# Three split stages instead of four, and two more landing slots, in a weight-streaming decoder layer on eight cores

## The chip, the cores and the metric

The kernel runs on the eight cores of one Trainium2 chip, as one program per core with no exchange between them. The time is the device time of the slowest core, in microseconds. Each core computes 64 of the 512 output tokens and reads nearly all weights itself. The engines are called PE (matrix products), ACT (ScalarE), DVE (VectorE) and SP (SyncE, which here only issues DMAs).

## The reference, cut to what matters

```python
def hybrid_mixer(x, ...):
    h = x @ w_in                     # split into c_q (512), c_kv (256), k_r (64), gate_b, gate_c, x_c (1024 each)
    q = rms_norm(c_q, q_norm_g) @ w_uq         # 8 heads of 128 + 64, the 64 rotated
    kv = rms_norm(c_kv, kv_norm_g) @ w_ukv     # 8 heads of 128 key + 128 value
    attn_out = causal_block_attention(q_full, k_full, v)
    conv_out = gate_b * causal_dwconv(gate_c * x_c, conv_w)
    return concat([attn_out, conv_out]) @ w_out
def conv_ffn(x, ...):
    gu = causal_dwconv(x @ w_gate_up, ffn_conv_w)      # 2048 -> 2 x 5632, three taps
    return (silu(gu[:5632]) * gu[5632:]) @ w_down
x = layer_norm(ALPHA * x + hybrid_mixer(x), ln1_g, ln1_b)
x = layer_norm(ALPHA * x + conv_ffn(x), ln2_g, ln2_b)
```

Everything is float32.

## The kernel before, in words

The weights are cut into **stages** of 128 x 2048 numbers (1 MB). In order they are: eight of keys (`kv0` to `kv7`, the input tokens with the key columns), four of query latents (`q0` to `q3`), the first four mixer stages (`mx0` to `mx3`), three of the query up-projection (`uq0` to `uq2`), mixer stages `mx4` to `mx23`, sixteen of the output projection (`out0` to `out15`), and then the feed-forward part in eleven chunks of eight stages of gate and up weights and four of down weights. The down stages of a chunk follow the gate and up stages of the next one, and the last four chunks' down stages come at the end.

A stage goes through three steps on three engines. A DMA lands it in a **raw slot**. Float32 is multiplied as the sum of a rounded high part and a low rest, so ACT rounds the raw stage into `wh` (L391) and DVE subtracts it to give `wl` (L396). PE then does its products with both (L536, and L833 for the down stages). Two rings limit how far each step runs ahead. `raw` has `RAW` slots, and `MORE` = 2 slots are added (`raw_more`) once the attention's room is free: the fourteenth output stage is the first to use them. A load waits until DVE has made the low part of the stage that held its slot. `wh` and `wl` have `SPLIT` stages; `split_high(s)` waits until PE has finished stage s - SPLIT. Two stages of raw weights are used unsplit (`uk` and `uv`, of the absorbed keys and values); their slots come free with the semaphores `qa_done` and `ov_done`.

The order on each engine is written by hand. In PE's loops `attention(j)` puts a piece of the attention behind mixer stage j. ACT and DVE run `mixer(j)` ahead of `after(stage)`, which splits the stage SPLIT further on. So what stands ahead of a split in these queues delays it. SP issues all loads in stage order, so one load that waits holds all later ones. The first load into `raw_more` waits for `ov_done`, which PE gives when the attention's values have been projected (L676, behind `out0`).

Four pieces belong to the edits. `cq` is the product of the query latents, copied out of the accumulator by ACT (L894 before); PE turns it (L583) and DVE and ACT scale and split it before the up-projection. The sums of squares of the keys are rooted for their norm (L888). `qat` are the absorbed queries, copied by ACT (L960) and DVE (L1263) after `qa_done`; PE's first block of scores (L642) waits for both copies. The last split stages ahead of the first layer norm are made before it, the others in it, between its steps (`after(S_OUT + 13)` and so on).

Of the kernel before, what the change touches and what calls it, by code (L numbers as in the profile page):

```python
# [17 lines left out]
ACT = mybir.ActivationFunctionType  # L18
# [14 lines left out]
Q_RANK = 512  # L33
# [13 lines left out]
ROWS = OWN + BACK  # L47
# [19 lines left out]
Q_MAX = max(b - a for a, b in zip(Q_CUT, Q_CUT[1:]))  # L67


RAW = 12  # L70
MORE = 2
EARLY = 2
LATE = 5
LAST_DOWNS = 4
PIECED = 3
SPLIT = 4
WARM_LN = 10
STAGE = 2048
SPREAD_FROM = 4
# [2 lines left out]
S_Q = S_KV + 8  # L82
# [105 lines left out]
def hybrid_layer(nc, consts, masks, vectors, positions, x_rows, x_kv, w_q, w_uq, w_uk, w_uv,  # L188
                 w_mix, w_out, w_gate_up, w_down, kv_gain, ln2_g, ln2_b, out):
    with ExitStack() as ctx:  # L190
# [23 lines left out]
        with ExitStack() as mixer_only:  # L214
# [11 lines left out]
            q_sq = mx_sb("q_sq", [ROWS, 3])  # L226
# [5 lines left out]
            qat = mx_sb("qat", [P, KVT, Q_ALL])  # L232
# [61 lines left out]
        qn, cq, b_tok = res[:, 0:HEADS * NOPE], res[:, HEADS * NOPE:HEADS * NOPE + Q_RANK], res[:, 1536:2048]  # L294
        squares = ct[:].rearrange("p r n -> p (r n)")
        kr_b = turns_lo[:, 0:TT, :]

        def bank(b):
            return psum[:, b, :]


        B_ACC = [0, 1]
# [553 lines left out]
        def _(act):  # L856
            def after(s):

                split_high(s + SPLIT)
# [21 lines left out]
            for t in range(TT):  # L881
# [2 lines left out]
            act.copy(kr, psum[:, B_KV[0]:B_KV[0] + TT, KV_RANK:KV_WIDE]).then_inc(kr_moved, 1)  # L884
            act.wait_ge(kvg_spread, 1)
            act.copy(kvg[:], bank(B_TURN)[:, 0:KV_RANK]).then_inc(kvg_moved, 1)
            act.wait_ge(kv_squared, TT)
            act.activation(kv_sq[:, 1, :], kv_sq[:, 0, :], ACT.Sqrt, bias=eps[:, 1:2],  # L888
                           scale=1.0 / KV_RANK).then_inc(kv_root, 1)
            after(S_Q + 2)  # L890


            act.wait_ge(stage_used, S_Q + 4)
            act.copy(cq, bank(B_ACC[0])[0:ROWS, :]).then_inc(cq_moved, 1)  # L894
            after(S_Q + 3)
            act.wait_ge(cq_moved, 1)
            act.activation(squares[0:ROWS, 0:Q_RANK], cq, ACT.Square, accum_out=q_sq[:, 0:1]).then_inc(q_squared, 1)
            act.wait_ge(q_squared, 1)
            act.activation(q_sq[:, 1:2], q_sq[:, 0:1], ACT.Sqrt, bias=eps[0:ROWS, 1:2],
                           scale=1.0 / Q_RANK).then_inc(q_root, 1)  # L900
# [37 lines left out]
            def mixer(j):  # L938
                if j == 2:
                    act.wait_ge(angle_step, N_ANGLE)  # L940
                    act.activation(cosines[:], turns, ACT.Sin)
                    act.activation(sines[:], ang, ACT.Sin).then_inc(cs_ready, 1)
                if j == 4:
                    act.wait_ge(c_turned, 1)
                    act.copy(krt[:], bank(B_KRT)[0:ROPE, :]).then_inc(ct_moved, 1)
                    act.copy(ct[:, 0, :], bank(B_CT[0])).then_inc(ct_moved, 1)
                if j == 1:
                    act.wait_ge(cq_gained, 1)
                    act.copy(cqh[:], cqt[:]).then_inc(cq_hi, 1)
                if j == 5:  # L950
                    act.wait_ge(q_turned, 1)
                    for n in range(2):
                        act.copy(qnt[:, n * 4 * ROWS:(n + 1) * 4 * ROWS],
                                 bank(B_QNT[n])[:, 0:4 * ROWS]).then_inc(qnt_moved, 1)
                if j == 7:
                    causal_mask()
                if j == 8:
                    act.wait_ge(qa_done, 1)
                    for n in range(2):
                        act.copy(qat[:, 0, n * 4 * ROWS:(n + 1) * 4 * ROWS],  # L960
                                 bank(B_QA[0][n])[:, 0:4 * ROWS]).then_inc(qat_moved, 1)
                if j in (11, 13, 15, 17, 19):
                    soft_max((j - 11) // 2)
                if j in (13, 15, 17, 19, 21):
                    move_probs((j - 13) // 2)
                if j in (3, 15):

                    act.wait_ge(cs_ready, 1)
                    if j == 15:
                        act.wait_ge(g_ready, 1)  # L970
                    act.wait_ge(stage_used, mix_stage(j) + 1)
                    act.copy(c_tok, bank(B_ACC[1])[0:XROWS, :]).then_inc(c_moved, 1)
                if j in (11, 23):

                    if j == 23:
                        act.wait_ge(b_turned, 1)
                    act.wait_ge(stage_used, mix_stage(j) + 1)
                    act.copy(b_tok, bank(B_ACC[j == 23])[0:ROWS, :]).then_inc(b_moved, 1)
                if j in (15, 27):
                    high_of_conv((j - 15) // 12)  # L980
                if j == 25:
                    act.wait_ge(ov_done, 1)
                    for n in range(2):
                        act.copy(mixh[:, 4 * n:4 * n + 4, :], bank(B_OV[n])[:, 0:4 * ROWS].rearrange(
                            "p (h n) -> p h n", n=ROWS)).then_inc(ov_hi, 1)
# [98 lines left out]
        def _(dve):  # L1084
            def after(s):
                split_low(s + SPLIT)
# [151 lines left out]
            def mixer(j):  # L1238
                if j == 2:
                    latent_keys()  # L1240
                if j == 3:
                    rotated_keys()
                if j == 4:
                    dve.wait_ge(c_turned, 1)
                    dve.tensor_copy(ct[:, 1, :], bank(B_CT[1])).then_inc(ct1_moved, 1)
                if j == 0:

                    dve.wait_ge(vec_landed, 16)
                    dve.wait_ge(cq_turned, 1)
                    dve.tensor_tensor(cqt[:], bank(B_CQT)[:, 0:QT * ROWS].rearrange("p (k n) -> p k n", n=ROWS),  # L1250
                                      over(vec[:, V_QG:V_QG + QT], QT, ROWS), ALU.mult).then_inc(cq_gained, 1)
                if j == 1:
                    dve.wait_ge(cq_hi, 1)
                    dve.tensor_tensor(cql[:], cqt[:], cqh[:].bitcast(F32), ALU.subtract).then_inc(cq_lo, 1)
                if j == 6:
                    dve.wait_ge(q_turned, 1)
                    for n in range(2):
                        dve.tensor_copy(qrt[:, n * 4 * ROWS:(n + 1) * 4 * ROWS],
                                        bank(B_QRT[n])[0:ROPE, 0:4 * ROWS]).then_inc(qrt_moved, 1)
                if j == 8:  # L1260
                    dve.wait_ge(qa_done, 1)
                    for n in range(2):
                        dve.tensor_copy(qat[:, 1, n * 4 * ROWS:(n + 1) * 4 * ROWS],  # L1263
                                        bank(B_QA[1][n])[:, 0:4 * ROWS]).then_inc(qat1_moved, 1)
                if j in (10, 12, 14, 16, 18):
                    maximum((j - 10) // 2)
                if j in (11, 13, 15, 17, 19):
                    normalise((j - 11) // 2)
                if j in (15, 17, 19, 21, 23):
                    move_values((j - 15) // 2)  # L1270
                if j in (7, 19):

                    half = (j - 7) // 12
                    dve.wait_ge(c_moved, half + 1)
                    dve.wait_ge(stage_used, mix_stage(j) + 1)
                    if half == 1:
                        dve.wait_ge(g_turned, 1)
                    dve.scalar_tensor_tensor(g_tok, bank(B_ACC[1 - half])[0:XROWS, :], keep_row[0:XROWS], c_tok, ALU.mult,
                                             ALU.mult).then_inc(g_ready, 1)
                if j in (10, 22):  # L1280
                    short_conv((j - 10) // 12)
                if j in (14, 26):
                    gate_conv((j - 14) // 12)
                if j in (15, 27):
                    low_of_conv((j - 15) // 12)
                if j == 25:
                    for n in range(2):
                        dve.wait_ge(ov_hi, n + 1)
                        dve.tensor_tensor(mixl[:, 4 * n:4 * n + 4, :], bank(B_OV[n])[:, 0:4 * ROWS].rearrange(
                            "p (h n) -> p h n", n=ROWS), mixh[:, 4 * n:4 * n + 4, :].bitcast(F32),  # L1290
                            ALU.subtract).then_inc(ov_lo, 1)
                if j >= 36:

                    n = j - 36
                    cols = slice(n * 512, (n + 1) * 512)
                    dve.wait_ge(rows_landed, 16)
                    dve.wait_ge(stage_used, mix_stage(j) + 1)
                    dve.scalar_tensor_tensor(res[:, cols], res[:, cols], ALPHA, bank(B_OUT[n])[0:ROWS, :],
                                             ALU.mult, ALU.add).then_inc(summed, 1)
                    dve.wait_ge(summed, n + 1)  # L1300
                    dve.bn_stats(stat[0:ROWS, n, :], res[:, cols]).then_inc(stats_taken, 1)
# [276 lines left out]
```

## Time and profile before

| what | value |
|---|---|
| time, median of 3 runs (lowest, highest) | 643.85 us (608.83, 643.93) |
| the profiled execution | 608.45 us |
| its span on the slowest core, core 4 | 606.7 us (all cores 601.1 to 606.7) |
| busy: PE, DVE, ACT | 559.6, 517.5, 410.2 us |
| moved by DMA | 198.59 MB, mean 327 GB/s |
| mean granted clock of the cores | 0.980 to 0.997 of 2.4 GHz |

The span runs from the first to the last instruction of a core, and 1.75 us of the execution's time lies around it. Busy times overlap, and matmuls are pipelined, so a busy PE isn't a PE at its peak. How fast the DMA moves over the span, and which engine ended the wait of which, say more than the sums.

### The profile page before, as it was taken

The numbers are of one execution on the slowest core, as the hardware profiler recorded it, in microseconds if no ns is written. First come the engines' busy times: TensorE is split into PE (matmuls) and PEld (weight loads), VectorE is DVE, ScalarE is ACT, GpSimd is POOL, SyncE is SP. The second block draws the span as 40 slices with busy tenths as digits, with TensorE's granted clock in tenths as the row PEclk, the third lists the DMA queues.
The fourth block names the chain that finished last, engine by engine and source line by source line (L and its number), as shares of the span: only waits on it lengthen the run. The fifth ranks groups of instructions, "written<-read, shape, count | busy, mean of one in ns | idle before, by whom it ended". The sixth has DMA issues, their size and how long they took to land.

```text
span 606.7 us, 6576 instructions; the slowest of 8 cores (601.1 to 606.7 us)
## 1 busy us (share of the span) xinstructions
PE 559.6 (92%) x2575; PEld 357.9 (59%) x2575; DVE 517.5 (85%) x473; ACT 410.2 (68%) x342; POOL 0.2 (0%) x4
## 2 busy tenths in 40 slices
PE   5998998999999989999999999999898998989783
PEld 5975674566765646665666566655544555546452
DVE  3897978766778889999988999997888878989887
ACT  4669866555557777777667777766666666666683
POOL 0000000000000000000000000000000000000000
PEclk9999999999999989999999999999999898998997
DMA  8999999999979999999999999999999999999991
GB/s 251 321 337 348 345 331 343 335 342 349 335 256 331 341 349 346 346 327 340 345 345 344 342 325 342 348 340 346 344 329 341 344 343 342 337 338 340 345 295 44
DMA packets 30015, 198.59 MB, mean 327 GB/s; under 512 B 3467, under 2 KB 4252, under 8 KB 7134
## 3 DMA queue, kind: packets, MB, share of 16 engines
q1 hardware_dynamic: 29696, 197.91, 96.3%
q8 instruction: 20, 0.33, 0.2%
q10 hardware_dynamic: 288, 0.26, 0.1%
q14 instruction: 11, 0.09, 0.0%
HBM read 197.64 MB, written 0.52 MB: 327 GB/s over the span
## 4 chain that ended last, share of the span: by engine, by line
DMA 40%; PE 34%; DVE 18%; ACT 5%; issue 1%; SPq 0%; DVEq 0%; ACTq 0%
PE psum L536 26%; DMA raw<-in_w_down 22%; DVE wl L396 14%; DMA raw<-in_w_gate_up 11%; DMA raw<-in_w_mix 5%; ACT wh L391 4%; DMA raw<-in_x_kv 2%; PE psum L666 1%; PE psum L642 1%; PE psum L833 1%; DVE y L1385 1%; PE psum L643 1%; DVE y_tap L1382 1%; PE psum L846 1%; PE psum L676 1%
## 5 line engine op out<-in xcount | busy, mean ns | idle before, releaser
L396 DVE TENSOR_TENSOR wl<-raw,wh 128x2048 fp32r<-128x2048 f32 (+3 forms) x180 | 375.5, 2103 | 72.2 <-ACT wh L391 71.3
L391 ACT CAST wh<-raw 128x2048 fp32r<-128x2048 f32 (+3 forms) x180 | 314.3, 1761 | 136.1 <-PE psum L536 50.3
L536 PE MATMUL psum<-wh,x1h 128*66 128x512 f32 x352 | 141.5, 402 | 5.8 <-DVE wl L396 3.9
L536 PE MATMUL psum<-wl,x1h 128*66 128x512 f32 x352 | 140.3, 399 | 0.0
L536 PE MATMUL psum<-wh,x1l 128*66 128x512 f32 x352 | 139.6, 397 | 0.0
L833 PE MATMUL psum<-wh,acts 128*128 128x512 f32 x172 | 71.9, 418 | 8.8 <-DVE wl L396 8.8
L536 PEld LDWEIGHTS psum<-wh,x1h 128*66 128x66 f32 x352 | 48.8, 139 | 46.4 <-DVE wl L396 9.2
L833 PE MATMUL psum<-wl,acts 128*128 128x512 f32 x172 | 68.9, 401 | 0.0
L536 PEld LDWEIGHTS psum<-wh,x1l 128*66 128x66 f32 x352 | 48.7, 138 | 34.1 <-issue 1.6
L536 PEld LDWEIGHTS psum<-wl,x1h 128*66 128x66 f32 x352 | 48.8, 139 | 30.2 <-issue 1.6
L536 PE MATMUL psum<-wh,xth 128*66 128x512 f32 (+1 forms) x160 | 63.5, 397 | 0.0
L536 PE MATMUL psum<-wh,xtl 128*66 128x512 f32 (+1 forms) x160 | 63.0, 394 | 0.0
L536 PE MATMUL psum<-wl,xth 128*66 128x512 f32 (+1 forms) x160 | 63.0, 394 | 0.0
L396 DVE TENSOR_TENSOR wl<-raw_more,wh 128x2048 fp32r<-128x2048 f32 x20 | 45.6, 2288 | 5.0 <-ACT wh L391 4.9
L833 PEld LDWEIGHTS psum<-wh,acts 128*128 128x128 f32 x172 | 32.9, 191 | 22.9 <-DVE wl L396 11.5
L391 ACT CAST wh<-raw_more 128x2048 fp32r<-128x2048 f32 x20 | 37.9, 1904 | 12.3 <-DMA raw_more<-in_w_gate_up 6.7
L833 PEld LDWEIGHTS psum<-wl,acts 128*128 128x128 f32 x172 | 33.0, 192 | 6.7
L536 PEld LDWEIGHTS psum<-wh,xtl 128*66 128x66 f32 (+1 forms) x160 | 21.9, 137 | 14.9
L536 PEld LDWEIGHTS psum<-wl,xth 128*66 128x66 f32 (+1 forms) x160 | 22.0, 137 | 13.8
L536 PEld LDWEIGHTS psum<-wh,xth 128*66 128x66 f32 (+1 forms) x160 | 22.0, 137 | 13.8 <-issue 0.3
L565 PE MATMUL psum<-wh 128*128 128x320 f32 x64 | 20.6, 323 | 7.9 <-DVE wl L396 7.9
L565 PE MATMUL psum<-wl,wh 128*128 128x320 f32 x64 | 20.3, 317 | 0.0
(180 smaller groups left out, 399.1 us busy)
## 6 DMA issues: line engine op xcount, KB each, us to landing
raw<-in_w_gate_up SPq DMA_DIRECT2D x76, 1024.0 KB, 29.9
raw<-in_w_down SPq DMA_DIRECT2D x35, 1024.0 KB, 32.4
raw<-in_w_mix SPq DMA_DIRECT2D x24, 1024.0 KB, 31.9
raw<-in_w_out SPq DMA_DIRECT2D x14, 1024.0 KB, 21.6
raw_more<-in_w_gate_up SPq DMA_DIRECT2D x12, 1024.0 KB, 32.4
raw_more<-in_w_down SPq DMA_DIRECT2D x6, 1024.0 KB, 31.3
raw<-in_x_kv SPq DMA_DIRECT2D x6, 832.0 KB, 15.1
raw<-in_w_q SPq DMA_DIRECT2D x4, 1024.0 KB, 24.4
```

What stands on the lines that cost most here:

```text
L391: nc.scalar.copy(wh[:, s % SPLIT, a:b], raw_of(s)[:, a:b]).then_inc(split_hi, 1)
L396: nc.vector.tensor_tensor(wl[:, s % SPLIT, a:b], raw_of(s)[:, a:b], wh[:, s % SPLIT, a:b].bitcast(F32), ALU.subtract).then_inc(split_lo, 1)
L536: ins = pe.matmul(dst, v(k), w[:, k, :], start=(first and k == 0 and q == 0), stop=(last_ and k == 3 and q == 2))
L565: last = pe.matmul(bank(B_KV[t])[:, 0:KV_WIDE], v[:, k, tok], w[:, k, SEQ:KV_UNIT], start=(s == S_KV and k == 0 and q == 0), stop=(s == S_ ...
L642: pe.matmul(dst, qat[:, r, q], ct[:, r, :], start=(r == 0), stop=False)
L643: pe.matmul(dst, qrt[:, q], krt[:], start=False, stop=False)
L666: last = pe.matmul(bank(B_PV[b % 2])[:, r * Q_MAX:r * Q_MAX + n], ctok[:, t, r * P:(r + 1) * P], pt[:, t, 0:n], start=(t == 0), stop=(t == ...
L676: last = pe.matmul(bank(B_OV[h // 4])[:, (h % 4) * ROWS:(h % 4 + 1) * ROWS], uv[:, r, h * VDIM:(h + 1) * VDIM], oct_[:, r, h * ROWS:(h + 1 ...
L833: last = pe.matmul(bank(B_DOWN[n]), acts[:, c % LAST_DOWNS, k, :], w[:, k, :], start=(c == 0 and k == 0 and q == 0), stop=(c == last_into( ...
L846: last = pe.matmul(bank(B_DOWN[n])[0:OWN, k * P:(k + 1) * P], x1t[:, 4 * n + k, BACK:ROWS], scaled_ident, start=False, stop=False)
L1382: dve.tensor_tensor(dst, gu[:, :, k:k + OWN], w, ALU.mult).then_inc(counted, 1)
L1385: dve.tensor_tensor(y[:, side], y[:, side], y_tap[:, side, part], ALU.add).then_inc(counted if part == 0 else ready, 1)
```

## The change

Five edits in one program: `RAW` goes from 12 to 14, so that the ring has fourteen slots in the mixer and sixteen after it; `SPLIT` goes from 4 to 3; ACT copies `cq` ahead of the key norm's root and of a split, and roots later; ACT copies its half of `qat` in step 7, behind the mask, instead of step 8; DVE copies its half in step 7 instead of 8.

```diff
-RAW = 12
+RAW = 14
-SPLIT = 4
+SPLIT = 3
...
             act.copy(kvg[:], bank(B_TURN)[:, 0:KV_RANK]).then_inc(kvg_moved, 1)
+            act.wait_ge(stage_used, S_Q + 4)
+            act.copy(cq, bank(B_ACC[0])[0:ROWS, :]).then_inc(cq_moved, 1)
+            after(S_Q + 2)
+            act.wait_ge(cq_moved, 1)
+            act.activation(squares[0:ROWS, 0:Q_RANK], cq, ACT.Square, accum_out=q_sq[:, 0:1]).then_inc(q_squared, 1)
+            after(S_Q + 3)
             act.wait_ge(kv_squared, TT)
             act.activation(kv_sq[:, 1, :], kv_sq[:, 0, :], ACT.Sqrt, bias=eps[:, 1:2],
                            scale=1.0 / KV_RANK).then_inc(kv_root, 1)
-            after(S_Q + 2)
-            act.wait_ge(stage_used, S_Q + 4)
-            act.copy(cq, bank(B_ACC[0])[0:ROWS, :]).then_inc(cq_moved, 1)
-            after(S_Q + 3)
-            act.wait_ge(cq_moved, 1)
-            act.activation(squares[0:ROWS, 0:Q_RANK], cq, ACT.Square, accum_out=q_sq[:, 0:1]).then_inc(q_squared, 1)
...
                 if j == 7:
                     causal_mask()
-                if j == 8:
                     act.wait_ge(qa_done, 1)
...
-                if j == 8:
+                if j == 7:
                     dve.wait_ge(qa_done, 1)
                     for n in range(2):
                         dve.tensor_copy(qat[:, 1, n * 4 * ROWS:(n + 1) * 4 * ROWS],
```

On ACT, behind the query stages: the squares of the keys (`ct,kv_sq`), two copies, the root, `cq` (written into `res`) and the splits (`wh<-raw`). Before:

```order
L391 CAST wh<-raw 128x2048 x6
L882 ACTIVATE ct,kv_sq<-psum 128x256 x4
L884 COPY turned<-psum 128x256
L886 COPY kvg<-psum 128x256
L888 ACT_TABLE_LOAD
L888 ACTIVATE kv_sq<-kv_sq,eps 128x4
L391 CAST wh<-raw 128x2048
L894 COPY res<-psum 66x512
L391 CAST wh<-raw 128x2048
L897 ACTIVATE ct,q_sq<-res 66x512
L899 ACTIVATE q_sq<-q_sq,eps 66x1
```

and now:

```order
L391 CAST wh<-raw 128x2048 x5
L882 ACTIVATE ct,kv_sq<-psum 128x256 x4
L884 COPY turned<-psum 128x256
L886 COPY kvg<-psum 128x256
L888 COPY res<-psum 66x512
L391 CAST wh<-raw 128x2048
L891 ACTIVATE ct,q_sq<-res 66x512
L391 CAST wh<-raw 128x2048
L894 ACT_TABLE_LOAD
L894 ACTIVATE kv_sq<-kv_sq,eps 128x4
L897 ACTIVATE q_sq<-q_sq,eps 66x1
```

One split fewer stands ahead of the squares, `cq` is copied straight behind `kvg`, and the table load with its two roots stands behind two splits instead of ahead of them.

On DVE, around mixer steps 6 to 10: `qrt` are the rotated queries, `angles<-psum,const,angles` the gated convolution input, `soft` the first maximum, which follows the first scores. Before:

```order
L1258 COPY qrt<-psum 64x264 x2
L396 TENSOR_TENSOR wl<-raw,wh 128x2048
L1278 SCALAR_TENSOR_TENSOR angles<-psum,const,angles 68x512
L396 TENSOR_TENSOR wl<-raw,wh 128x2048
L1263 COPY qat<-psum 128x264 x2
L396 TENSOR_TENSOR wl<-raw,wh 128x2048 x2
L1189 TENSOR_REDUCE soft<-psum 106x1
```

and now:

```order
L1255 COPY qrt<-psum 64x264 x2
L396 TENSOR_TENSOR wl<-raw,wh 128x2048
L1270 SCALAR_TENSOR_TENSOR angles<-psum,const,angles 68x512
L1275 COPY qat<-psum 128x264 x2
L396 TENSOR_TENSOR wl<-raw,wh 128x2048 x3
L1186 TENSOR_REDUCE soft<-psum 106x1
```

The copy of `qat` stands ahead of one split more. The rows of the other splits are the same in number and place all through the program, but each now belongs to a stage one earlier than before, since `after(s)` splits s + 3. So the last split ahead of the first layer norm is that of `out15` instead of the first gate stage, and the three inside the norm are the first three gate stages.

## Rows read from the trace of the kernel before

**Rows 1.** The page's slices: GB/s in 40 equal slices of the span, and the DMA's totals.

```profile
GB/s 251 321 337 348 345 331 343 335 342 349 335 256 331 341 349 346 346 327 340 345 345 344 342 325 342 348 340 346 344 329 341 344 343 342 337 338 340 345 295 44
DMA packets 30015, 198.59 MB, mean 327 GB/s; under 512 B 3467, under 2 KB 4252, under 8 KB 7134
```

**Rows 2.** The chain that ended last, in the mixer: start us, us, what.

```profile
54.41 0.46 PE psum L583 x4
54.87 16.64 PE psum L536 x72
...
93.94 1.90 issue
95.85 1.94 PE psum L642 x4
...
171.55 38.95 PE psum L536 x168
```

**Rows 3.** SP's queue: start us, us until the last of its issues, what, count.

```profile
124.57 34.71 SPq L479 DMA_DIRECT2D raw<-in_w_out  x8
168.54 0.80 SPq L479 DMA_DIRECT2D raw_more<-in_w_out  x2
...
171.93 23.82 SPq L479 DMA_DIRECT2D raw<-in_w_gate_up  x11
```

**Rows 4.** Busy time by stretch; the last three columns are PE's clock, the DMA's share, GB/s.

```profile
165.00:170.00 5.00, 5.00 (x40) 4.33 (x40) 4.94 (x4) 2.56 (x3) 0.00 (x0) 1.00 0.56 205
170.00:175.00 5.00, 5.00 (x26) 3.10 (x25) 1.73 (x1) 2.56 (x2) 0.00 (x0) 1.00 0.77 259
175.00:180.00 5.00, 5.00 (x24) 2.91 (x22) 4.48 (x5) 3.55 (x4) 0.00 (x0) 1.00 1.02 315
180.00:185.00 5.00, 5.00 (x23) 2.95 (x22) 3.65 (x2) 4.97 (x4) 0.00 (x0) 1.00 0.95 279
```

**Rows 5.** ACT's instructions around the copy of the query latents (L894).

```profile
50.49 1.28 ACT L888 ACT_TABLE_LOAD   x1
51.78 0.30 ACT L888 ACTIVATE kv_sq<-kv_sq,eps 128x4 f32<-128x4 f32 x1
51.99 1.88 ACT L391 CAST wh<-raw 128x2048 fp32r<-128x2048 f32 x1
53.78 0.57 ACT L894 COPY res<-psum 66x512 f32<-66x512 f32 x1
```

**Rows 6.** DVE's instructions: the low part of `uq1`, the latent keys, its half of `qat`.

```profile
61.50 2.29 DVE L396 TENSOR_TENSOR wl<-raw,wh 128x2048 fp32r<-128x2048 f32 x1
...
64.00 1.66 DVE L1156 SCALAR_TENSOR_TENSOR ctok<-psum,kv_sq,kvg 128x256 f32<-128x256 f32 x4
...
94.98 0.77 DVE L1263 COPY qat<-psum 128x264 f32<-128x264 f32 x2
```

**Rows 7.** The chain that ended last, from the first layer norm on.

```profile
217.00 2.20 DVE wl L396
...
295.00 1.86 PE psum L833 x8
...
297.12 1.02 PE psum L846 x8
...
337.28 0.33 DVE y L1382
...
337.98 0.43 DVE y L1385
...
353.24 32.71 DMA raw<-in_w_down
...
581.62 11.92 DVE wl L396 x17
```

**Rows 8.** Busy time (PE, PEld, DVE, ACT) in two stretches of twelve feed-forward stages each.

```profile
307.30:337.60 30.30, 30.30 (x138) 19.70 (x138) 26.87 (x19) 23.29 (x16) 0.00 (x0) 1.00 1.00 343
...
402.70:439.70 37.00, 32.64 (x139) 19.29 (x139) 31.82 (x26) 24.71 (x18) 0.00 (x0) 1.00 1.00 344
```

More of the change, by code:

```diff
@@ L1259, in mixer @@
                                         bank(B_QRT[n])[0:ROPE, 0:4 * ROWS]).then_inc(qrt_moved, 1)
-                if j == 8:
[L1261 to L1264, printed above, removed]
                 if j in (10, 12, 14, 16, 18):
@@ L1279, in mixer @@
                                              ALU.mult).then_inc(g_ready, 1)
+                if j == 7:
+                    dve.wait_ge(qa_done, 1)
+                    for n in range(2):
+                        dve.tensor_copy(qat[:, 1, n * 4 * ROWS:(n + 1) * 4 * ROWS],
+                                        bank(B_QA[1][n])[:, 0:4 * ROWS]).then_inc(qat1_moved, 1)
                 if j in (10, 22):
```

## Prediction, made before the changed kernel ran

> **What bounds the kernel now.** I began with the page's slices, to see whether any resource is full through the span. The DMA is: 325 to 349 GB/s in nearly every slice, with dips in the first two, in the twelfth (256) and at the end [rows 1]. At 343 GB/s, the rate of a quiet feed-forward stretch [rows 8], 198.59 MB take 579 us of a span of 606.7; the rest is start, the dip and the tail. Next I read the chain that ended last in order of time, to see who sets the pace where. From 54 to 210 us it runs through PE, with one hole of 1.9 us ahead of the first scores [rows 2]; then through the layer norm and DVE; from 353 us through loads that wait out their turn in a full queue, 32.7 us each [rows 7]. So PE and DVE work off a backlog after the mixer, and from 353 us on stages are used as they land. Then SP's queue, for what held the DMA in the dip: eight loads are out by 159.3 us, the next goes at 168.54, when the attention's values are done, and eleven gate loads trail from 171.93 to 195.8 [rows 3]. The stretches show the price: 205, 259, 315 and 279 GB/s from 165 to 185 us [rows 4]. Against 343 that is 343 x 20 less 1058 x 5, so 1570 KB or 4.6 us.
>
> The end is therefore the moment at which `raw_more` opens, plus the rest of the weights at the DMA's pace, plus a tail. An edit counts if it moves that moment, fills the dip, or makes the engines slower than the DMA for so long that they are still behind at the end.
>
> **Query latents sooner.** ACT copied `cq` at 53.78 behind a table load of 1.28, a root of 0.30 and a split of 1.88 [rows 5]. Now it waits only for the last query stage on PE, some 49.7 us: I count back from 54.4, less a first mixer stage of 2.77 (72 products in 16.64 us are six stages, [rows 2]) and a wait of 2 us. So it is done at 50.3 and PE can turn it behind `mx0`, at 52.3 instead of 54.41. But the next stage, `mx1`, must be split, and with three split stages and the new order ACT reaches it only at 50.2: 1.9 for the high part, 2.3 for the low [rows 5, 6], ready at 54.4, where PE started it at 54.87 before. The gain is 0.2 to 0.4 us, not two; I take 0.2.
>
> **One split less ahead, 55 to 75 us.** Here ACT and DVE carry the norms and rotations among the splits, and each of these now stands ahead of a split that PE needs one stage sooner. I walk the queues with 1.9, 2.3 and 2.77 per stage. The table load and both roots now stand ahead of `mx3`'s split: its low part ends at 60.5, PE wants it at 60.0. The latent keys (1.66, and a reciprocal, [rows 6]) stand ahead of `uq1` instead of `uq2`: low part from 64.9 to 67.2, PE wants it at 66.1. The rotated keys (four operations on DVE, 1.2 by the sizes of its other rows) stand ahead of `uq2`: 70.6, where PE wants it at 70.0. PE ends the up-projection 2.1 us later than before. From there its stages have attention between them and the splits are ahead. Bounds: 0, if the waits overlap with stages that weren't needed yet, and 3.5, if each is paid by itself. I take +2.1.
>
> **Absorbed queries sooner.** The hole of 1.90 us ahead of the scores [rows 2] ends with DVE's half of `qat`, at 94.98 for 0.77 [rows 6]; that copy stood behind two splits that wait for landings. Now both copies stand straight behind `qa_done`. With PE 2.1 us later that comes at 90.5, the copies end at 91.5, and PE is at the scores at 95.9: no wait. The gain is the hole, -1.9. The price is that DVE and ACT now wait for `qa_done` ahead of the split of `mx10`, which ends at 95.3, while PE wants it only behind the scores, near 99. That cover is 4 us. So the scores begin at 95.9 where they began at 95.85, and everything behind them up to `ov_done` stays: sum -0.2 + 2.1 - 1.9 = 0.0, bounds -2.3 and +1.5.
>
> **Two more slots.** They let SP issue further ahead, but not move bytes while the DMA is full. In the dip, SP waits for `ov_done`, and no slot helps. What deeper slots can give is the time after it: gate loads are handed out as slots come free [rows 3], and the last two stretches lose 92 GB/s x 5 us, 460 KB or 1.3 us [rows 4]. One of the two slots goes to the split ring, since DVE frees a slot one stage later where PE sets the pace. So about one load more is out from 175 us on. Bounds 0 and -2.5 (the 1.3, and a third of what 165 to 175 us lose, if earlier issues keep the queue deeper ahead of the hole). I take -0.5.
>
> **The layer norm.** Before, the first gate stage was split ahead of the norm; now its low part is the first of the three inside it, the split at 217.00 for 2.20 [rows 7]. PE starts the first gate stage at 219.2 instead of 217, and stays 2.4 us later. Cost: 2.4 us on PE. Cover: the backlog doesn't hold the DMA, as in this kernel, where chain and DMA part from 217 to 353 us at 325 GB/s or more per slice [rows 1]. If the cover is gone it is paid in full, which is part of the next point.
>
> **Three split stages in the feed-forward part.** Twelve stages take PE 30.3 us when it doesn't wait, DVE up to 31.8 [rows 8]; the DMA brings them in 12 x 1.049 MB / 343 GB/s = 36.7. With three split stages, stage s + 3 is split between PE's end of s and its start, so within two of PE's stages. The split takes 1.9 + 2.3 = 4.2. Two gate stages give 5.5: 1.3 to spare. Two down stages give 3.7 (1.86 each, [rows 7]): 0.5 short, and there DVE also has the convolution (0.33 a product, 0.43 a sum, [rows 7]; 1.1 and 0.8 in pieces, and the gating). Walking one chunk through, PE waits 1.3, 0.3, 1.5 and 0.6 us around the down stages: 30.3 + 3.8 = 34.1 per twelve stages. That is slower than before and still faster than the DMA. Does the backlog go? From PE's first gate stage at 219.2, half a chunk and its slow start reach 243; then one chunk with two convolutions 34.5, one with the residual added (1.02 a stage, [rows 7]) 35.2, five at 34.1, and three of eight stages, which DVE's 22 us of work and the spare 1.3 keep at 23.0. The last down stages begin at 552, and fifteen of them at 2.3 end at 587. The low parts ended at 581.62 + 11.92 = 593.5, as the bytes landed [rows 7]. So 6 us remain, and the cost is nothing. Bounds: 0, and 7 us for each microsecond by which a chunk exceeds 35.
>
> The Trainium skill's page Perfetto Trace Analysis, section Optimization Strategy, holds that the same gap repeating on the engine that should be saturated can mean too few buffers for the next tile. That speaks against this edit: by it PE's waits of 3.8 us a chunk would be added to the kernel, seven times, so 27 us. The trace says otherwise as long as the DMA is the full one: in the second stretch of the two PE already idles 4.4 of 37.0 us [rows 8], and the span doesn't feel it.
>
> **The sum.** 608.45 of the profiled execution, + 0.0 for the mixer, - 0.5 for the dip, 0 for the norm and the feed-forward part: 608.0. That execution agrees with the lowest run shown, 608.83; the median, 643.85, is 5.8% above it, and nothing in this trace is of an execution that took so long. I forecast for executions like the one profiled.
>
> **The rivals.**
> *The mixer gains.* If the waits between 55 and 75 us don't come (ACT and DVE were idle now and then there), the hole of 1.9 and the 0.2 are left as gain, `ov_done` comes 2.1 us sooner, and the dip loses what I gave it at most: 608.45 - 2.1 - 1.2 = 605.2. For it: stages there wait for landings, too, and landings don't move. Against it: the keys' and rotations' work has no other place in DVE's queue.
> *Three stages are too few.* The feed-forward part falls behind the DMA and ends by PE and DVE. It decides from 35.0 us per chunk, 0.9 over my count; at 36 the end is 7 us later, 615; at 37 it is 14 later, 622. For it: my count has only 6 us to spare in 330, and DVE's 31.8 leaves little. Against it: DVE has five idle microseconds in each 36.7. This is the way to a slower kernel. The Trainium skill's page named above speaks for it.
> *The slots do nothing.* The loads wait longer in the queue and land when they did, the dip included: 608.5. For it: 32.7 us from issue to landing are already ten loads [rows 7].
>
> **How the numbers follow.** The forecast gets 0.55 (own range 606.5 to 610), the idle slots 0.16, the gaining mixer 0.12, the short split ring 0.17, of which 0.05 beyond 2%. The first two are hardly to be told apart in time. The range goes from 604.5, under the gaining mixer, to 614, most of the short ring: 2 in 10 or less are left out. A change under 2% of 608, 12 us, can't be told from none with this measurement. Faster by that would need the DMA to move faster, which no edit does: even without any dip it is 4.6 us. So 0.02 faster, 0.06 slower, 0.92 within.
>
> **What would show it.** In the changed kernel's profile: `cq` copied near 50 us, but PE's first product behind it no sooner than 54; waits of PE for `wl` between 60 and 72 us; no hole ahead of the first scores, which start within 1 us of 95.9; the first `raw_more` load within 1.5 us of 168.5 and the twelfth slice still low; the first gate product near 219; PE's waits for `wl` around the down stages, near 27 us in all; the chain going over to the DMA later than 353 us, near the end. Wrong would be: a chain that never returns to the DMA, a DMA share under 1 between 220 and 590 us, or scores that start 2 us from where they did.

## Result and the profile after

The changed kernel takes 616.80 us (median of four runs, 616.69 to 617.01). The runs of before that it is compared with took 608.83 and 610.24; two further ones, 643.85 and 643.93, were disturbed; such runs are left out of every comparison and count below, though many of them have cores with a low clock too, in kernels with idle products as in the others. The ratio is 1.0107, interval 1.0083 to 1.0132: 1% slower, inside the 2% that had the chance of 0.92, but above the predicted range's 614.

The first view is the list of cores of the profiled execution: span, and mean granted clock of PE.

```profile
core: us from the first to the last instruction, mean granted TensorE clock
core 0: 615.2 us, clock 0.940
core 1: 615.2 us, clock 0.936
core 2: 614.5 us, clock 0.937
core 3: 614.5 us, clock 0.940
core 4: 608.4 us, clock 0.991
core 5: 603.0 us, clock 0.989
core 6: 614.5 us, clock 0.941
core 7: 614.9 us, clock 0.940
```

Two kinds of core stand here. Cores 4 and 5 end at or below 608.4, which with 1.8 us around the span is 610.2, against the 608.0 forecast. The other six end at 614.5 to 615.2 with a clock of 0.94. In the four runs 18 of 32 core-runs are of this second kind (median 614.7; the others 607.9), at least two in each run, and always in neighbouring pairs; in one run it was cores 0 and 1 alone. One such pair is enough to set the time.

The page's slices are of core 1, one of the six: the granted clock in tenths and GB/s, each slice 15.4 us.

```profile
PEclk9998999999999978888888888999999999999997
GB/s 254 334 340 333 349 336 338 340 341 343 307 266 345 341 346 340 350 327 345 330 346 347 345 324 337 344 342 344 340 330 338 338 338 347 337 335 341 323 178 34
```

Until the thirty-eighth slice the DMA is about as full as in [rows 1]. What is new is the run of 8s in the clock. The stretches of core 0 show it from near (the last three columns are clock, DMA share, GB/s):

```profile
215.00:220.00 5.00, 0.72 (x5) 0.41 (x3) 4.11 (x8) 2.81 (x10) 0.00 (x0) 0.74 1.02 341
220.00:225.00 5.00, 5.00 (x15) 2.78 (x14) 4.57 (x7) 2.60 (x5) 0.00 (x0) 0.58 1.01 349
...
230.00:235.00 5.00, 5.00 (x20) 2.94 (x19) 3.90 (x2) 3.25 (x3) 0.00 (x0) 0.81 1.01 346
385.00:390.00 5.00, 4.99 (x22) 3.76 (x20) 3.30 (x2) 4.46 (x4) 0.00 (x0) 0.81 1.00 356
...
395.00:400.00 5.00, 4.36 (x16) 2.04 (x17) 4.93 (x7) 2.63 (x4) 0.00 (x0) 1.00 0.97 336
...
585.00:590.00 5.00, 4.79 (x19) 3.07 (x18) 5.00 (x3) 3.91 (x3) 0.00 (x0) 1.00 0.92 242
590.00:595.00 5.00, 4.92 (x20) 3.60 (x20) 5.00 (x7) 4.76 (x9) 0.00 (x0) 1.00 0.61 183
```

PE rests in the layer norm (0.72 of 5 us busy), its clock falls from 2.4 to 1.2 GHz (0.50, from 217.4 to 224.2 us in the records), returns to 1.00 for 3 us, and from 227.3 to 390.8 it is 0.81. All eight cores have the stretch at 0.50; the six also have the one at 0.81. At the end DVE and PE are full while the DMA runs dry: the last bytes have landed and the stages are still being worked off.

What that does to a chunk is read from the chain. On core 4, which kept its clock (start us, us, what):

```profile
350.54 11.28 PE psum L536 x48
...
384.49 11.36 PE psum L536 x48
...
418.52 11.36 PE psum L536 x48
...
477.02 32.96 DMA raw<-in_w_gate_up
...
583.36 11.93 DVE wl L396 x17
```

and on core 0:

```profile
349.73 1.80 ACT wh L391
...
386.44 1.80 ACT wh L391
...
433.52 11.28 PE psum L536 x48
...
467.47 11.36 PE psum L536 x48
...
581.30 20.64 DVE wl L396 x21
```

At 1.00 the same row comes back after 33.95 and 34.03 us, where 34.1 was forecast, and the chain goes over to the DMA at 477.02. At 0.81 it comes back after 36.71 us, the pace of the DMA (36.7), so the backlog isn't worked off. PE starts the first gate stage of the ninth chunk at 498.1 on core 0, against 483.1 on core 4 (forecast 483.2). The chain of core 0 never returns to the DMA, and the last low parts end at 601.94 against 595.29. Of 15 us lost, 8.3 were cover and 6.7 reach the end.

The mixer came out as the sum said. The chain of core 4 there, the core of [rows 2], to which it answers:

```profile
73.91 0.87 PE psum L602 x8
...
96.30 1.72 PE psum L642 x4
...
171.76 38.95 PE psum L536 x168
```

The hole ahead of the first scores is gone, the scores start 0.45 us from where they did, and the long row of output stages 0.21 us. SP's first loads into an added slot go at 168.8 on core 4 (count, shortest, median and longest ns, first and last start), against 168.54 in [rows 3]:

```profile
L479 SPq DMA_DIRECT2D raw_more<-in_w_out x2: 327/380/432, 168.8 to 169.1; - x2
```

### The profile page after: what moved, and what is told of

Same layout as the page of the kernel before. It is cut to its first block, busy times and chain, and to the rows that moved or that the text cites. A ratio compares the mean times of both kernels' runs of the same rounds, so it can differ in the third digit from the quotient of the medians.

```text
span 615.2 us, 6577 instructions; the slowest of 8 cores (603.0 to 615.2 us)
## 1 busy us (share of the span) xinstructions
PE 577.6 (94%) x2575; PEld 370.3 (60%) x2575; DVE 518.1 (84%) x473; ACT 409.4 (67%) x342; POOL 0.2 (0%) x4
## 4 chain that ended last, share of the span: by engine, by line
PE 71%; DVE 20%; ACT 4%; DMA 2%; issue 1%; SPq 0%; DVEq 0%; ACTq 0%
PE psum L536 60%; DVE wl L396 15%; ACT wh L391 3%; DMA raw<-in_x_kv 2%; PE psum L565 2%; PE psum L833 1%; PE psum L666 1%; PE psum L642 1%; PE psum L643 1%; DVE y L1382 1%; PE psum L846 1%; DVE y_tap L1379 1%; PE psum L781 1%; PE psum L676 1%; PE psum L626 1%
## 5 line engine op out<-in xcount | busy, mean ns | idle before, releaser
L396 DVE TENSOR_TENSOR wl<-raw,wh 128x2048 fp32r<-128x2048 f32 (+3 forms) x182 | 380.4, 2107 | 78.1 <-ACT wh L391 77.1
L391 ACT CAST wh<-raw 128x2048 fp32r<-128x2048 f32 (+3 forms) x182 | 318.1, 1762 | 122.8 <-PE psum L536 96.5
L536 PE MATMUL psum<-wh,x1h 128*66 128x512 f32 x352 | 146.3, 416 | 8.9 <-DVE wl L396 8.9
L536 PE MATMUL psum<-wl,x1h 128*66 128x512 f32 x352 | 145.1, 412 | 0.0
L536 PE MATMUL psum<-wh,x1l 128*66 128x512 f32 x352 | 144.6, 411 | 0.0
L833 PE MATMUL psum<-wh,acts 128*128 128x512 f32 x172 | 74.3, 432 | 9.0 <-DVE wl L396 8.5
L536 PEld LDWEIGHTS psum<-wh,x1h 128*66 128x66 f32 x352 | 51.0, 145 | 49.8 <-issue 12.6
L536 PEld LDWEIGHTS psum<-wh,x1l 128*66 128x66 f32 x352 | 51.1, 145 | 35.5 <-issue 0.6
L536 PEld LDWEIGHTS psum<-wl,x1h 128*66 128x66 f32 x352 | 51.2, 145 | 32.0 <-issue 0.4
L833 PE MATMUL psum<-wl,acts 128*128 128x512 f32 x172 | 70.2, 408 | 0.0
L536 PE MATMUL psum<-wh,xth 128*66 128x512 f32 (+1 forms) x160 | 64.1, 401 | 1.8 <-DVE wl L396 1.8
L536 PE MATMUL psum<-wl,xth 128*66 128x512 f32 (+1 forms) x160 | 63.6, 398 | 0.0
L536 PE MATMUL psum<-wh,xtl 128*66 128x512 f32 (+1 forms) x160 | 63.6, 397 | 0.0
L833 PEld LDWEIGHTS psum<-wh,acts 128*128 128x128 f32 x172 | 34.0, 198 | 27.0 <-DVE wl L396 17.3
L396 DVE TENSOR_TENSOR wl<-raw_more,wh 128x2048 fp32r<-128x2048 f32 x18 | 41.1, 2288 | 5.8 <-ACT wh L391 5.6
L391 ACT CAST wh<-raw_more 128x2048 fp32r<-128x2048 f32 x18 | 34.3, 1904 | 9.8 <-PE psum L536 6.9
L833 PEld LDWEIGHTS psum<-wl,acts 128*128 128x128 f32 x172 | 34.2, 199 | 6.0
L536 PEld LDWEIGHTS psum<-wh,xth 128*66 128x66 f32 (+1 forms) x160 | 22.2, 139 | 16.0 <-DVE wl L396 1.9
L536 PEld LDWEIGHTS psum<-wh,xtl 128*66 128x66 f32 (+1 forms) x160 | 22.2, 139 | 15.2 <-issue 0.6
L536 PEld LDWEIGHTS psum<-wl,xth 128*66 128x66 f32 (+1 forms) x160 | 22.2, 138 | 14.1 <-issue 0.4
L565 PE MATMUL psum<-wh,wl 128*128 128x320 f32 x64 | 20.8, 324 | 0.0
```

The costliest lines, as they stand in the source:

```text
L391: nc.scalar.copy(wh[:, s % SPLIT, a:b], raw_of(s)[:, a:b]).then_inc(split_hi, 1)
L396: nc.vector.tensor_tensor(wl[:, s % SPLIT, a:b], raw_of(s)[:, a:b], wh[:, s % SPLIT, a:b].bitcast(F32), ALU.subtract).then_inc(split_lo, 1)
L536: ins = pe.matmul(dst, v(k), w[:, k, :], start=(first and k == 0 and q == 0), stop=(last_ and k == 3 and q == 2))
L565: last = pe.matmul(bank(B_KV[t])[:, 0:KV_WIDE], v[:, k, tok], w[:, k, SEQ:KV_UNIT], start=(s == S_KV and k == 0 and q == 0), stop=(s == S_ ...
L833: last = pe.matmul(bank(B_DOWN[n]), acts[:, c % LAST_DOWNS, k, :], w[:, k, :], start=(c == 0 and k == 0 and q == 0), stop=(c == last_into( ...
```

## Experiments

**Theory.** With three split stages the first gate stage's low part is made inside the norm. PE rests longer there, its clock falls, the cores start again together, and on some of them the clock is then held at 0.81 for some 160 us. Four split stages could absorb that, three can't. **Rivals:** three stages are too few at any clock; the slots do it; the moved copies do it; the clock falls by itself, whatever PE does in the norm.

In the table a core-run is one core in one compared run; "low" are those with a mean clock under 0.96, with the median of their spans. When the clock was low is known only for the profiled run of each kernel; in the others the mean stands for it. The first four experiments form one group, the next four a second on the same chip, e9 and e10 a third on another chip, and e11 and e12 a fourth on the first chip. Each group has runs of before beside it; they took 613.60, 613.85, 612.76 and 619.71 us, so only the ratios go across.

| kernel | low core-runs | their span, others | ratio to before, interval |
|---|---|---|---|
| before (first group) | 30 of 192 | 610.0, 608.8 | 1 |
| before (second) | 28 of 176 | 608.9, 608.3 | 1 |
| before (third) | 6 of 184 | 612.4, 608.4 | 1 |
| before (fourth) | 8 of 160 | 619.2, 614.8 | 1 |
| e1_edits_only | 14 of 72 | 609.5, 609.0 | 0.9999 (0.9979 to 1.0020) |
| e2_split3_raw12 | 20 of 32 | 614.7, 608.3 | 1.0052 (1.0027 to 1.0077) |
| e3_late_gate | 50 of 72 | 608.2, 608.3 | 0.9986 (0.9963 to 1.0009) |
| e4_after_warm | 0 of 40 | none, 610.0 | 1.0005 (0.9979 to 1.0031) |
| e5_after_again | 22 of 40 | 614.9, 610.7 | 1.0047 (1.0021 to 1.0073) |
| e6_before_no_warm | 52 of 64 | 609.2, 607.5 | 1.0010 (0.9987 to 1.0032) |
| e7_late_gate_warm | 0 of 72 | none, 608.2 | 0.9986 (0.9966 to 1.0005) |
| e8_after_early_gate | 30 of 48 | 613.6, 610.7 | 1.0034 (1.0015 to 1.0052) |
| e9_old_order | 26 of 72 | 613.0, 610.0 | 1.0042 (1.0024 to 1.0060) |
| e10_edits_warm | 0 of 96 | none, 610.0 | 1.0016 (0.9996 to 1.0037) |
| e11_after_warm3 | 0 of 64 | none, 615.9 | 1.0010 (0.9988 to 1.0032) |
| e12_old_order_warm3 | 0 of 80 | none, 615.5 | 0.9993 (0.9976 to 1.0010) |

**The moved copies alone.**

```diff
 (against the changed kernel)
-RAW = 14
+RAW = 12
-SPLIT = 3
+SPLIT = 4
```

> Only the moved copies (query latents, absorbed queries) and the later root, with four split stages and twelve slots. Restart theory (the changed kernel is slow because PE stands still longer in the first layer norm on every core, all cores restart together, and six of eight are then granted 0.81 of the clock for 163 us): PE restarts at 217 as before, no 0.81 stretch, scores 2 us sooner, 605 to 608.5 us. Ring theory (the 0.81 stretch, and the loss, come from three split stages or the deeper queue in the feed-forward part itself): also no 0.81 stretch. Moved-copies theory (the edits in the mixer bring it): 0.81 near 227 us and 615 to 617 us.

No change in the time, and the low clock is about as frequent as in before (14 of 72 against 30 of 192), so the copies aren't the cause. Inside, they do more than forecast: the chain of core 4 has the end of the up-projection (L602) and the first scores at

```profile
72.22 0.87 PE psum L602 x8
...
94.65 1.72 PE psum L642 x4
```

against 71.51 and 95.85 [rows 2] before. PE starts `out1` at 166.89, 1.4 us sooner than before, and the time doesn't show it.

**Three split stages without the slots.**

```diff
 (against the changed kernel)
-RAW = 14
+RAW = 12
```

> The changed kernel with twelve slots. Restart theory and ring theory by three split stages: the same clock, 0.81 on several cores from 227 us on, 615 to 619 us, since the slots have no part in it; by the backlog a stretch in which the DMA runs dry is possible and would show as a share under 1 between 240 and 400 us. Theory of the deeper queue: no 0.81 stretch and 608 to 610 us.

As slow as the changed kernel on that chip (1.0052 and 1.0047), with the same 614.7 on the low cores. The slots show no effect; the split ring is the cause, alone or through the norm.

**Four split stages, the first gate stage split inside the norm as with three.**

```diff
 (against the kernel before; the loop's last step, then inside the norm)
-                if j < 37:
+                if j < 36:
...
-            after(S_OUT + 13)
+            after(S_OUT + 12)
...
-            after(S_OUT + 14)
+            after(S_OUT + 13)
...
+            after(S_OUT + 14)
```

> The kernel before, four split stages and twelve slots, but the first gate stage is split inside the first layer norm as in the changed kernel, so PE's first gate product comes at 219.3 instead of 216.8. Restart theory: a 0.50 stretch of 6.8 us on all cores, then 0.81 on some pairs of cores for about 163 us; the four split stages may hide part of that, 608 to 616 us. Ring theory: clock at 0.98 to 1.00 after 224 us, 608 to 610 us.

This separates the two halves of the theory. The low clock comes as often as with three stages (50 of 72), with four stages and twelve slots, and costs nothing: 608.2 on low cores, 608.3 on the others. The chain of its core 4, at 0.81 from 229.3 to 390.3:

```profile
319.34 15.91 PE psum L536 x60
...
353.71 15.75 PE psum L536 x60
...
389.20 14.18 PE psum L536 x60
...
420.74 14.01 PE psum L536 x60
...
466.53 34.52 DMA raw<-in_w_gate_up
...
583.98 11.92 DVE wl L396 x17
```

At 0.81 a chunk takes 34.37 us, at 1.00 31.54. The first is under the DMA's 36.7 and the second catches up; the chain is on the DMA from 466.53. Beside e2 it is the plainest pair: on the low cores, with the same clock, four split stages end at 608.2 and three at 614.7. The two kernels also differ in the moved copies, but with four split stages these leave low cores at 609.5 (e1), and without them three still end at 613.0 (e9).

**No rest in the norm.** Eight idle products (identity by constants, into a bank that is free there) behind the norm's transposes; nothing reads them.

```diff
 (against the changed kernel)
+            pe.wait_ge(summed, NB)
+            for _ in range(8):
+                pe.matmul(bank(B_GUT[1])[:, 0:320], ident, const[:, 0:320], start=True, stop=True)
```

> The changed kernel with eight idle products of 320 columns on PE between the transposes of the layer norm and the first gate stage, which fill the wait of 4.5 us; they write a bank that nothing reads and leave the output as it was. Restart theory: PE's clock stays at 1.00 through the norm or falls for less, no 0.81 stretch, all cores at 602 to 609 us, time 608 to 611 us. Ring theory: 0.81 from 227 us on as in the changed kernel, 615 to 617 us.

PE's instructions around the first gate product (start us, us, and idle time before in brackets), core 4 of the changed kernel and of this one:

```profile
213.86 1.44 PE L761 MATMUL psum<-const,res 66*128 66x66 f32 x16 [0.88 <-DVE res L1324]
219.57 0.66 PE L536 MATMUL psum<-wh,x1h 128*66 128x512 f32 x1 [4.27 <-DVE wl L396]
```

```profile
213.34 1.44 PE L761 MATMUL psum<-const,res 66*128 66x66 f32 x16 [0.88 <-DVE res L1328]
214.61 4.52 PE L767 MATMUL psum<-const 128*128 128x320 f32 x16
219.05 0.41 PE L536 MATMUL psum<-wh,x1h 128*66 128x512 f32 x1
```

The rest of 4.27 us is filled, the first gate product takes 0.41 and not 0.66 us, and in the profile no core has a 0.50 in the norm or a 0.81 after it. The cores at 614.9 us are gone. The ratio falls from 1.0047 (in e5) to 1.0005, though the two intervals overlap. Five runs carry this; e7 and e11 are without low cores too.

**The changed kernel again, beside these runs.** No edit.

> The changed kernel once more, on the chip of the other runs of this group, so that its cores can be set beside theirs. By the first group: 0.81 from 227 us on for 163 us on half of the cores or more, in whole pairs; those cores near 614.7 us, the others near 608; time 616 to 618 us, 0.3 to 1.1% over the kernel before.

22 of 40 core-runs low, 614.9. That is the 614.7 of the result, though before takes 4 us more here than there: the low cores are set by engines, before by the DMA. So the same slow cores read 1.0107 there and 1.0047 here.

**The kernel before, made to rest.** It has ten idle products of its own ahead of the norm's transposes.

```diff
-WARM_LN = 10
+WARM_LN = 0
```

> The kernel before without the ten idle products that PE does at the end of the output projection; nothing that the result needs is left out. Split stages, slots and orders are those of before. Restart theory: PE rests from 210 us on, its clock is at 0.50 for 6.8 us on every core, and 0.81 follows on far more cores than in the kernel before (there about one core-run in six), as with the late gate (two in three); four split stages hide it, so the time stays within 0.3% of before. If the 0.81 stretch came from the late gate stage or from three split stages as such: clock 0.98 and more, one core-run in six or fewer at 0.94.

52 of 64 low, all eight cores in the profile, at 609.2: the same result as e3 from the other side. Rest brings the 0.81, and with four split stages it is hidden: the time is within the noise of before's, although the low cores' median is 1.7 us over the others'.

**e3 with eight idle products.** Its edit is e3's and e4's together.

> Four split stages, the first gate stage split inside the norm, and eight idle products of PE in the wait ahead of it. Restart theory: no 0.50 stretch in the norm and the share of cores with 0.81 from 227 us on falls from two in three to the one in six of the kernel before or less. If the lateness of the gate stage itself is what counts: two in three as without the idle products. The time is within 0.5% of before either way.

50 of 72 low core-runs become 0 of 72, and the time stays. So a clock that falls by itself, whatever PE does in the norm, is ruled out as the cause.

**The first gate stage's low part ahead of the norm again, with three split stages.**

```diff
 (against the changed kernel)
-                if j < 37:
+                if j < 38:
...
-            after(S_OUT + 13)
+            after(S_OUT + 14)
...
-            after(S_OUT + 14)
+            after(S_OUT + 15)
...
-            after(S_OUT + 15)
```

> The changed kernel with the first gate stage's low part moved ahead of the first layer norm, into the step of the second sum; the norm then starts about 1.5 us later and the first gate product comes near 218.3 instead of 219.4. Restart theory: PE's rest is 1 us shorter, 0.50 lasts 3.4 or 6.8 us, and the share of cores at 0.81 falls if 3.4 is seen, stays if 6.8; cores at 0.81 end near 613.5, others near 608. Theory that only the lateness of the stages counts: all cores 1 us sooner than in the changed kernel, 615.5 to 616.5 us.

PE starts the first gate stage at 217.69 instead of 219.57, having rested 2.22 and 1.69 us around the transposes. Still 30 of 48 are low. In its profile three of the low cores were at 0.50 for only 3.4 us, and cores 0 to 3, at 0.50 for 6.8 us, weren't low. So a stage split in time isn't enough, and the length of the 0.50 doesn't say what follows.

**Three stages and the slots, the old order of the copies and the root.**

```diff
 (against the kernel before, so that ACT's cq and qat and DVE's qat stand as there)
-RAW = 12
+RAW = 14
...
-SPLIT = 4
+SPLIT = 3
```

> Three split stages and fourteen slots as in the changed kernel, but the query latents, the key norm's root and both copies of the absorbed queries in the places of before. By the walk through the mixer: without the moved copies the hole ahead of the first scores is back or larger, the scores start near 98 us or later instead of 95.9 to 96.1, and everything behind them is 2 us or more later; cores at 0.81 of the clock end 2 us later than the changed kernel's 614.8, near 617, cores without it 0 to 2 us later. If the moved copies were worth nothing: scores at 96, 614.8 and 608 us.

The time is no worse without the moved copies, and the walk that put the scores near 98 us was wrong. The chain of its core 4:

```profile
72.06 0.87 PE psum L602 x8
...
94.46 1.72 PE psum L642 x4
```

From L602 to the scores it takes 22.40 us here, 22.43 in e1, 22.39 in the changed kernel and 24.34 before, all on core 4. Over the eight cores (from the first product of L602 to that of L642) it is 22.4 in e9 and in the changed kernel, 22.4 to 23.2 in e1 and 22.9 to 24.5 before. So either edit alone closes the hole or most of it. On core 4 the up-projection ends 0.55 us later than before with three stages and the slots alone, 0.71 with the copies alone, and 2.40 with both. Over the cores the first product of L602 starts at 71.0 to 73.7 us before, 71.1 to 72.5 in e1, 71.6 to 72.9 in e9 and 73.0 to 74.0 in the changed kernel. But in e12, whose mixer is that of e9, it starts at 71.9 to 74.4, and e9 ran on another chip; so what each edit costs the up-projection isn't settled.

The low cores end at 613.0, 1.9 us sooner than in e5, and the scores start 1.7 us sooner (94.33 against 96.05, medians of the eight cores): where engines set the end, the mixer's gain counts; in e1, where the DMA does, it didn't.

**Four stages, twelve slots, moved copies, three idle products**: e1 and three products of e4.

> Four split stages, twelve slots, the moved copies, and three idle products on PE in the wait ahead of the first gate product (1.7 us, so that gate is not late): a version meant to beat both. Restart theory: no 0.50 stretch in the norm, 0.81 from 227 us on in fewer than one core-run in six; the scores 2 us sooner than before; the DMA still sets the end, so 0.2 to 0.6% under the kernel before. Rival: the end is the DMA's and the moved copies are hidden, 0.999 to 1.001 of before.

No low core, and no gain. It was the candidate to beat both kernels and doesn't. PE starts `out1` at 164.9 to 167.1 us over its cores, against 166.4 to 169.1 in the profile of before (another execution, perhaps another chip), and the time doesn't show that either.

**Three idle products in the changed kernel, and in e9's.** Otherwise e4's edit.

> The changed kernel with three idle products on PE behind the norm's transposes (some 1.7 us by the 4.52 that eight took), instead of eight. Restart theory (PE's long rest before the first gate stage is what brings the granted clock of 0.81): no stretch at 0.50 near 217 us, at most one core-run in ten at a mean clock under 0.96, a twelve-stage chunk of 34.0 us on all cores, cores of 608 to 611 us, ratio to before 0.998 to 1.003. Rival (three split stages are too few by themselves, whatever the clock): chunks over 35 us, ratio 1.004 to 1.008. Rival (the clock falls on its own dates): half of the core-runs at 0.94 and 614 to 615 us, as without the idle products.

> Three split stages and fourteen slots, the copies and the root in their old order, and three idle products behind the norm's transposes. Restart theory: as the run beside it, no 0.81; and, since the old order reaches the first scores near 94.2 and not 96.1, the first load into the added slots goes out near 166.6 instead of 168.7. If that moment sets the end, 2 us less than the run beside it, ratio 0.995 to 0.999; if the DMA's pace takes it back, the same as the run beside it within 1 us, ratio 0.998 to 1.003.

No low core in 144, with 1.83 us of idle products. In this group before had 8 of 160, and no changed kernel without idle products ran; the shares to compare with are its 18 of 32 and 22 of 40. One sign was wrong: the stretch at 0.50 didn't go. Five of e11's cores and two of e12's were at 0.50 for 3.4 us between 218 and 224 us, and none at 0.81 after it. Core 4 of e11 is one of them; 2.61 us of rest are left, and its products take 0.66 us:

```profile
219.99 0.66 PE L536 MATMUL psum<-wh,x1h 128*66 128x512 f32 x1 [2.61 <-DVE wl L396]
```

The chain of e11's core 3:

```profile
349.61 11.28 PE psum L536 x48
...
383.56 11.28 PE psum L536 x48
...
409.44 34.23 DMA raw<-in_w_down
```

With three split stages, fourteen slots and a full clock a chunk takes 33.95 us and the chain reaches the DMA at 409. That refutes "too few at any clock". The ratios, 1.0010 and 0.9993, support it less: from 240 to 560 us the DMA moved 336 GB/s on core 4 of both, against 340 in the profiles of before and of the changed kernel, and a chunk took it 37.5 us (12 x 1.049 MB), which would hide 36.7 too. In e12 the scores came at 95.88 on core 4 (94.4 to 96.8 over the cores), not near 94.2, so what it was to tell about the first slot's moment wasn't tested.

## Why the prediction was wrong

**The mixer: right in the sum, half right in its terms.** Forecast 0.0, measured +0.2 at `out1` on core 4 (168.54 against 168.32). `cq` was copied near 50 (50.07 on core 4), as said, but PE's first product of `mx1` started at 54.83, against 54.68 before: the gain of 0.2 didn't come. The +2.1 of the up-projection was 2.40, the -1.9 of the hole -1.95. The prediction gave the first to three stages and the second to the moved copies. But e9 has no hole without the moved copies, and in e1 they close it, or most of it, with four stages; so the gain of 1.9 isn't theirs alone. How the 2.4 divides stays open, as said under e9. I walked the queues for the whole change and never for each part.

**The rule that the end follows the opening of `raw_more`.** Not borne out, though not excluded by e1 alone: `out1` came 1.4 us sooner on core 4 (1.25 by the medians of the cores), and the ratio stayed at 0.9999 with an interval down to 0.9979, which is 1.3 us. In e10 `out1` was some 2 us sooner than in before's profile, at 1.0016 (0.9996 to 1.0037). Where the DMA took it back the traces don't tell.

**Slots, -0.5.** No effect seen: e2, without them, has the changed kernel's ratio, and from 165 to 185 us core 4 of the changed kernel moved 254 GB/s, against a mean of 264 in [rows 4].

**The layer norm: the step that failed.** "PE starts the first gate stage at 219.2 instead of 217, and stays 2.4 us later" came true to 0.4 us, and its cover held. What the step left out is that PE does nothing in those us: its rest ahead of the gate grows from 1.68 to 4.27 us on core 4, the clock falls to 0.50, and on 18 of 32 core-runs 0.81 follows. The trace of before shows what can follow a rest. These are two products of its core 4, the first one of the gate and one from 1.5 us later:

```profile
216.76 0.41 PE L536 MATMUL psum<-wh,x1h 128*66 128x512 f32 x1 [1.68 <-issue]
218.25 0.63 PE L536 MATMUL psum<-wh,x1h 128*66 128x512 f32 x1
```

The clock fell to 0.50 there too, on this core from 218.1 to 221.5 us, and on six of before's eight cores in the norm (3.4 us on four, 6.8 on two); on none of them did 0.81 follow. I read [rows 7] for the split's time and not for PE's clock after it. But no core of before's profile has the 0.81, and its low core-runs were few (30 of 192 in the first group, at a median 1.2 us over the others'), so no row showed the price.

**Three split stages: right at 1.00, mis-sized at 0.81.** 34.1 us a chunk was forecast and 34.0 measured; PE's waits for `wl` were 14.3 us at L833 and 7.3 at L536 from 230 to 590 us on core 4, so 21.6, against 27. All durations, though, came from rows with a clock of 1.00 [rows 8]. At 0.81 three stages take 36.7, four 34.4. So the 0.9 us between my count and the 35.0 that decides was spent nearly three times over, as 2.6, and core 0 shows what was named as a sign of being wrong: a chain that never returns to the DMA. The rival "three stages are too few" named the place, the point of 35.0 and for a chunk of 36 the end at 615; what it lacked was the clock as its reason. Its chance of 0.17 rested on errors in my count, and the count wasn't the risk.

The Trainium skill's page Perfetto Trace Analysis (section Optimization Strategy) had been weighed as a rival of 27 us. On cores at full clock the trace went against it: the waits are there (21.6 us of the 27 forecast), and core 4 ends 1.7 us behind before's (span 608.4 against 606.7), not 27. On the low cores buffers were too few, but for 6.7 us.

**Open.** What decides whether 0.81 follows a rest: PE rested 0.88 + 1.68 us on before's core 4 (16% low), 0.88 + 2.61 in e11 (none), 2.22 + 1.69 in e8 (63%), 3.15 + 1.32 in e6 (81%), 0.88 + 4.27 in the changed kernel (56%). That the cores start together, which the theory holds to matter, no run tested. Why before's own low core-runs take 0.6 to 4.4 us longer than its others, by group, isn't known either. And why core-runs that aren't low take 610 us rather than 608.5 in e4, e5, e8, e9 and e10; the intervals of the ratios don't settle it.

## What to carry to other kernels

Check a cover against the slowest clock that the kernel can meet, not only the one in the profile: scale PE's rows, add the waits, and compare with the pace of what should be the bound. A buffer that is idle at full clock can be the reserve that hides a slow stretch. When an edit moves work into a serial part, look at what the engine that then rests does afterwards, and walk each part of a joint change by itself.

## What the runs showed of the hardware

The granted clock has a third value beside 0.50 and 1.00. It was 0.81 for 158 to 164 us in every profile that had it, began 3 to 8 us after a stretch at 0.50 in the norm, and ended near 390 us (387 to 392) while PE went on working. It came in pairs of neighbouring cores. The stretch at 0.50 isn't enough for it: six of before's cores and five of e11's had one in the norm, and none of these had 0.81 after it. Idle products that shortened PE's rest removed it in five kernels: no low core-run in the 352 compared.

The Trainium skill's page TensorE: Matmul & The Clock Gate (section Seeing it yourself) tells of a limiter that takes the whole die to 13/16 of the clock when a third core of the die begins dense products, and holds it while the load lasts. 13/16 is 0.8125, and the trace agrees with the level. It differs in the rest: in one run a single pair of cores had a low mean clock, the stretch ended under load, and from 59 us until the norm all eight cores of the changed kernel's profile worked at 1.00.

A run at the DMA's pace and a run at the engines' also look different in their spread: the changed kernel's four times lie within 0.32 us, the two of before 1.4 us apart. Where it ran again, its five times (e5) lie within 0.94 us and the 22 of before beside it within 5.1.
